# A real-input Fourier mixer computed on 129 of its 256 token frequencies, two column groups to a product

## The chip, the cores and the metric

The kernel runs on one core of a Trainium2 chip, in one launch. The metric is the device time of that launch in microseconds (us); what is compared is the median over runs. Six instruction streams share the work: TensorE (PE, with its weight loads PEld), VectorE (DVE), ScalarE (ACT), GpSimd (POOL) and the queue of SyncE (SP), which issues nearly all loads. They wait for each other on counting semaphores.

## The reference

Two transformer blocks over 256 tokens of width 2048, in float32. The change lies in the first block's mixer:

```python
def fourier_mix(h):
    B, L, D = h.shape
    hg = h.astype(F32).reshape(B, L, FNET_GROUPS, FNET_GROUP_DIM)   # 8 groups of 256 columns
    return jnp.fft.fftn(hg, axes=(1, 3)).real.reshape(B, L, D).astype(h.dtype)

# first block (c, x, weights given; rms_norm divides by the root of the mean square)
sh1, sc1, g1, sh2, sc2, g2 = jnp.split((silu(c) @ w_mod + b_mod)[:, None, :], 6, axis=-1)
h = rms_norm(x, norm_g[0]) * (1 + sc1) + sh1
x = x + g1 * rms_norm(fourier_mix(h) @ fnet_w_out, norm_g[1])
x = x + g2 * rms_norm(sqrelu_mlp(modulate(rms_norm(x, norm_g[2]), sh2, sc2), w_mlp_in, w_mlp_out), norm_g[3])
# then a second block with three kinds of attention, a memory of 256 tokens (w_mem_kv) and another MLP
```

Each group is a two-dimensional transform over 256 tokens and 256 columns, of which only the real part is kept.

## The kernel before, in words

Products are made in fp32r tiles, with each operand split into a high and a low part ("hi", "lo"), three matmuls for each product: hi x hi, hi x lo, lo x hi. Weights come in chunks of 512 KB; ScalarE copies a chunk to `wh` (`hi_static`, L1082), VectorE subtracts that from the raw chunk for the low part (`lo_static`, L1527), and TensorE multiplies (`T_chunk`, `N_chunk`).

SP loads in one written order into a ring of slots (`raw`, twelve, later four more places and two in `raw_u`): 32 tiles of `sc1`, then for each of 16 chunks of `w_mem_kv` two tiles of `sh1`, then 32 tiles of `g1` with the first four `fnet_w_out` chunks among the last of them, then the other 28 chunks each with a tile of `sc2`, and so on. A load waits in SP's queue until its slot's last user is done, and all later loads wait behind it. Two kinds of user matter here. A modulation tile is used by TensorE in `mod_rows` (L586, four tiles at a time) or by VectorE in `gemv` (L1552, one tile); tiles 4 to 7 of `g1` are VectorE's. A chunk is used up when its matmuls are done (`chunk_used`). The first load into `raw_u` waits for the eighth `p_lo`.

The mixer has three steps.

* `dft_tokens(g)`: the token transform, eight groups of twelve matmuls of 512 columns (256 cosine, 256 sine), for groups 0 to 5 before the memory's product, group 6 after its fourth chunk, group 7 after all of it. ScalarE copies the result to `praw` (`tok_out`, L1140).
* `p_hi(g)`, `p_lo(g)`: the results are scaled by `a1` (cosine) and `na1` = -`a1` (sine), split into hi and lo, `pdft` having room for two groups; the first frequency gets the shift's part (`p_lo_first`).
* `dft_features(g)`: the transform over columns, 24 matmuls of 256 columns. `fm_hi` (ScalarE) and `fm_lo` (VectorE) take it from PSUM into `xt`. Between these products TensorE makes `mod_rows` for tiles 8 to 24 of `g1` (`G1_ROWS_AT`), one stage of four tiles after each of the groups 1 to 5; VectorE makes the sums of `g1` tiles 6 and 7 behind `p_lo(1)` (`G1_AT`).

After that TensorE multiplies by `fnet_w_out`: four column groups g of eight chunks i (32 chunks in all). After chunk (0, 4) it makes `gate_rows` (L722), the sum of `g1` over its partitions. VectorE multiplies that in two halves by `norm_g[1]` (`gate`, L1718), after chunk (0, 6) and after (1, 1); the norm's row lies in the one tile `slot`, which POOL fills again (`side_gain`, L419) once the first half is used.

Of the kernel before, what the change touches and what calls it, by code (L numbers as in the profile page):

```python
# [27 lines left out]
F32 = mybir.dt.float32  # L28
# [6 lines left out]
P = 128  # L35
# [12 lines left out]
MODN = KT * D // MODC  # L48

# [22 lines left out]
def program(nc, x, c, w_mod, b_mod, norm_g, w_mlp_in, w_mlp_out, fnet_w_out, mem, attn_g, w_in, gla_w2, gla_b,  # L72
# [3 lines left out]
    with ctx:  # L76
# [19 lines left out]
        def const(name, shape, dt, size=4):  # L96
# [27 lines left out]
        praw = at("praw", [P, 2, HALVES, D], F32, O_U)  # L124
# [11 lines left out]
                                        for i, n in enumerate(("qg", "kg", "bg", "eg", "qd", "kd", "soff")))  # L136
# [29 lines left out]
        siluc, a1, na1, s1, a2, s2, vtmp = (const(n, [P, KT], F32)  # L166
                                            for n in ("siluc", "a1", "na1", "s1", "a2", "s2", "vtmp"))
# [3 lines left out]
        dc = const("dc", [P, 2], F32)  # L171
# [28 lines left out]
        G_ML2 = G_WO + GQ  # L200

# [95 lines left out]
        def _(sp):  # L297
            def load(cc, view):
# [107 lines left out]
        def _(pool):  # L406
# [27 lines left out]
            pool.wait_ge(sem("dft_d"), 8)  # L434
# [53 lines left out]
        def _(pe):  # L488
# [127 lines left out]
            def dft_tokens(g, beside=None):  # L616
# [71 lines left out]
            def dft_features(g):  # L688
                pe.wait_ge(sem("p_lo"), g + 1)
                if g >= 2:  # L690
                    pe.wait_ge(sem("fm_lo"), g - 1)
                for dq in range(2):
                    o = ps[:, g % 2, dq * S:(dq + 1) * S]
                    for kt in range(2):
                        for part in range(2):
                            lhs = slice(part * S + dq * P, part * S + (dq + 1) * P)
                            mv_ = slice(part * S, (part + 1) * S)
                            start = dq == 0 and kt == 0 and part == 0
                            mm(o, dfth[:, kt, lhs], pdft[:, g % 2, kt, 0, mv_], start=start, stop=False, skip_group_check=True)
                            mm(o, dftl[:, kt, lhs], pdft[:, g % 2, kt, 0, mv_], start=False, stop=False, skip_group_check=True)  # L700
                            last = mm(o, dfth[:, kt, lhs], pdft[:, g % 2, kt, 1, mv_], start=False,
# [1602 lines left out]
```

## Time and profile before

| | |
|---|---|
| Median of three runs | 2141.73 us (2141.72 to 2143.09) |
| Profiled execution | 2140.67 us, of which the span of the profile is 2138.7 us |
| TensorE busy, weight loads | 98%, 83% of the span |
| VectorE, ScalarE, GpSimd busy | 62%, 46%, 2% |
| HBM read | 473.02 MB, 224 GB/s over the span |
| Token products (L625) | 96 matmuls, first at 34.8, last at 137.0 us |
| Feature products (L699, L700, L701) | 192 matmuls, 139.2 to 172.6 us |
| `fnet_w_out` chunks | from 172.7 to 265 us |

All times in views count from the start of the span. A line such as L586 is a line of the kernel before; "x16" counts instructions that were merged; what stands in brackets is the time that the engine stood idle before, and what ended it. The busy time of TensorE holds the overlap of pipelined matmuls: a matmul of 512 columns shows some 0.39 us, and the next starts 0.23 us after it.

### The profile page before, as it was taken

The numbers are of one execution on the slowest core, as the hardware profiler recorded it, in microseconds if no ns is written. First come the engines' busy times: TensorE is split into PE (matmuls) and PEld (weight loads), VectorE is DVE, ScalarE is ACT, GpSimd is POOL, SyncE is SP. The second block draws the span as 40 slices with busy tenths as digits, with TensorE's granted clock in tenths as the row PEclk, the third lists the DMA queues.
The fourth block names the chain that finished last, engine by engine and source line by source line (L and its number), as shares of the span: only waits on it lengthen the run. The fifth ranks groups of instructions, "written<-read, shape, count | busy, mean of one in ns | idle before, by whom it ended". The sixth has DMA issues, their size and how long they took to land.

```text
span 2138.7 us, 30220 instructions
## 1 busy us (share of the span) xinstructions
PE 2096.8 (98%) x11177; PEld 1764.5 (83%) x11177; DVE 1316.0 (62%) x1310; ACT 985.5 (46%) x1261; POOL 46.5 (2%) x71
## 2 busy tenths in 40 slices
PE   6899999999999999999999999999999999999999
PEld 3767878888888888887988888888888888888887
DVE  3878987656655655656767476555645655554553
ACT  4344355444344443434555567553434434343442
POOL 0010000000000000001100000000000000000000
PEclk9999999999999999999999999999999999999999
DMA  9999997677667667666665555566566656656654
GB/s 388 383 394 395 389 391 213 213 222 210 211 221 208 216 213 219 210 211 215 198 179 158 155 158 181 193 182 191 189 196 187 190 193 189 190 190 194 188 191 154
DMA packets 219374, 479.52 MB, mean 224 GB/s; under 512 B 14764, under 2 KB 15144, under 8 KB 218520
## 3 DMA queue, kind: packets, MB, share of 16 engines
q1 hardware_dynamic: 211956, 450.98, 65.1%
q0 software_dynamic: 6656, 26.21, 3.9%
q8 instruction: 60, 0.98, 0.2%
q10 hardware_dynamic: 676, 1.14, 0.1%
q14 instruction: 26, 0.21, 0.0%
HBM read 473.02 MB, written 5.25 MB: 224 GB/s over the span
## 4 chain that ended last, share of the span: by engine, by line
PE 89%; DVE 4%; DMA 3%; ACT 2%; issue 1%; SPq 1%; DVEq 0%; ACTq 0%
PE ps L537 46%; PE ps L499 21%; PE ps L504 11%; DVE acc L1552 2%; DMA raw<-in_w_mod_dram 1%; PE ps L521 1%; PE ps L523 1%; PE ps L522 1%; DMA raw<-in_w_mem_kv_dram 1%; PE ps L586 1%; PE ps L795 1%; PE ps L793 1%; PE ps L794 1%; PE ps L909 1%; PE ps L625 1%
## 5 line engine op out<-in xcount | busy, mean ns | idle before, releaser
L1527 DVE TENSOR_TENSOR wl<-raw,wh 128x1024 fp32r<-128x1024 f32 x684 | 808.2, 1222 | 314.1 <-ACT wh L1082 313.0
L1082 ACT ACTIVATE wh<-raw 128x1024 fp32r<-128x1024 f32 x684 | 696.7, 1054 | 522.4 <-DMA raw<-in_w_down_dram 161.9
L499 PE MATMUL ps<-xt,wh 128*128 128x512 f32 x1984 | 623.4, 395 | 1.6 <-DVE xt L1766 0.8
L537 PE MATMUL ps<-wh,u 128*128 128x512 f32 x2176 | 584.7, 389 | 1.0 <-DVE u L2052 0.6
L537 PEld LDWEIGHTS ps<-wh,u 128*128 128x128 f32 x2176 | 407.4, 188 | 85.8 <-DVE u L2052 1.0
L504 PEld LDWEIGHTS ps<-xt,wl 128*128 128x128 f32 x1984 | 372.7, 188 | 88.0
L504 PE MATMUL ps<-xt,wl 128*128 128x256 f32 x1984 | 389.7, 278 | 0.0
L537 PE MATMUL ps<-wl,u 128*128 128x512 f32 x1088 | 335.2, 389 | 0.0
L499 PEld LDWEIGHTS ps<-xt,wh 128*128 128x128 f32 x1984 | 302.5, 189 | 4.0 <-issue 2.5
L537 PE MATMUL ps<-wh,xt 128*128 128x512 f32 x960 | 269.1, 394 | 4.1 <-DVE wl L1527 2.8
L537 PEld LDWEIGHTS ps<-wl,u 128*128 128x128 f32 x1088 | 204.2, 188 | 42.4
L537 PEld LDWEIGHTS ps<-wh,xt 128*128 128x128 f32 x960 | 177.6, 188 | 43.8 <-issue 4.7
L537 PE MATMUL ps<-wl,xt 128*128 128x512 f32 x464 | 143.3, 390 | 0.0
L1816 DVE TENSOR_TENSOR tmp<-ps,tmp 128x1024 f32<-128x1024 f32 x30 | 36.7, 1225 | 160.9 <-ACT tmp L1271 160.9
L1271 ACT ACTIVATE tmp<-ps 128x1024 f32<-128x1024 f32 x30 | 30.8, 1027 | 184.5 <-PE ps L504 184.5
L1552 DVE SCALAR_TENSOR_TENSOR acc<-raw,siluc,acc 128x1024 f32<-128x1024 f32 x78 | 100.2, 1285 | 14.0 <-DMA raw<-in_w_mod_dram 10.6
L537 PEld LDWEIGHTS ps<-wl,xt 128*128 128x128 f32 x464 | 87.1, 188 | 18.6
L521 PE MATMUL ps<-xt,wh 128*128 128x256 f32 x256 | 73.5, 287 | 8.3 <-DVE wl L1527 7.1
L522 PE MATMUL ps<-xt,wh 128*128 128x256 f32 x256 | 72.4, 283 | 0.0
L523 PE MATMUL ps<-xt,wl 128*128 128x256 f32 x256 | 72.4, 283 | 0.0
L1273 ACT ACTIVATE u<-tmp 128x1024 f32 (+1 forms) x30 | 31.8, 1060 | 79.6 <-DVE tmp L1818 79.6
L1318 ACT ACTIVATE tmp<-y 128x512 f32 (+1 forms) x30 | 18.7, 624 | 96.7 <-DVE y L1900 68.3
(298 smaller groups left out, 1383.2 us busy)
## 6 DMA issues: line engine op xcount, KB each, us to landing
raw<-in_w_mod_dram SPq DMA_DIRECT2D x144, 512.0 KB, 9.8
raw<-in_w_mlp_in_dram SPq DMA_DIRECT2D x128, 512.0 KB, 3.8
raw<-in_w_mlp_out_dram SPq DMA_DIRECT2D x128, 512.0 KB, 4.8
raw<-in_w_up_dram SPq DMA_DIRECT2D x128, 512.0 KB, 3.8
raw<-in_w_down_dram SPq DMA_DIRECT2D x128, 512.0 KB, 3.7
raw<-in_w_in_dram SPq DMA_DIRECT2D x96, 512.0 KB, 3.8
slot<-in_w_mod_dram POOLq DMA_DIRECT2D x32, 512.0 KB, 5.2
raw<-in_w_out_dram SPq DMA_DIRECT2D x32, 512.0 KB, 3.7
```

What stands on the lines that cost most here:

```text
L499: mm(ps[:, 4 * par + j, :], wh[:, at, t, j * P:(j + 1) * P], flat(xt[:, kt, :, :]), start=kt == 0, stop=kt == KT - 1, skip_group_check=True)
L504: return mm(ps[:, 4 * par + j, 0:S], wl[:, s, t, j * P:(j + 1) * P], xt[:, kt, 0, :], start=False, stop=kt == KT - 1, skip_group_check=True)
L521: mm(o, a, xt[:, kt, 0, :], start=first and j % 2 == 0, stop=False, skip_group_check=True)
L522: mm(o, a, xt[:, kt, 1, :], start=False, stop=False, skip_group_check=True)
L523: last = mm(o, b, xt[:, kt, 0, :], start=False, stop=end, skip_group_check=True)
L537: last = mm(o, act[:, kt, z, half * P:(half + 1) * P], w, start=kt == 0 and n == 0, stop=kt == KT - 1 and n == 2, skip_group_check=True)
L1082: A(flat(wh[:, i, :, :]), tile_at(landed[0]), ACT.Copy).then_inc(sem("w_hi"), 1)
L1271: A(tmp[:, :, :], ps[:, b0:b0 + 4, S:2 * S], ACT.Copy).then_inc(sem("up_lo"), 1)
L1273: A(u[:, bass.ds(p * 8 + 4 * e, 4), 0, :], tmp[:, :, :], ACT.Copy).then_inc(sem("u_hi"), 1)
L1527: V.tensor_tensor(flat(low_at(s)), tile_at(s), flat(wh[:, i, :, :]).bitcast(F32), ALU.subtract).then_inc(sem("w_lo"), 1)
L1552: V.scalar_tensor_tensor(out=t, in0=tile_at(s), scalar=siluc[:, kt:kt + 1], in1=t, op0=ALU.mult, op1=ALU.add).then_inc(mod_used(mod_c(c0, ...
L1816: V.tensor_tensor(tmp[:, :, :], ps[:, b0:b0 + 4, 0:S], tmp[:, :, :], ALU.add).then_inc(sem("evacuated"), 1)
```

## The change

The input is real, so token frequency 256 - k is the conjugate of frequency k. Only frequencies 0 to 128 are computed (`NF` = 129; the matmul takes 130 of each half so that its width is even). Two groups g make one pair q: `pdft` holds 258 cosine columns (2 x 129) and 254 sine columns (2 x 127, the first and last sine being zero), and `dft_features(q)` makes 24 matmuls for a pair of groups instead of 24 for each. The even part (from cosines) and the odd part (from sines) lie side by side in a bank; the negated `na1` is gone, since the results are formed as difference (frequencies 1 to 127) and as sum, written backwards (129 to 255). ScalarE copies the odd part and the two outer columns (`fm_parts`), VectorE makes the two sums into `praw` (`fm_sum`), and `fm_hi`, `fm_lo` split a pair's result of 1024 columns. Both first pairs are prepared ahead. `mod_rows` for `g1` come after pairs 1, 2 and three times after pair 3. `raw_u` and `side_gain` wait for the last `fm_lo`, since `praw` now holds results until then. `gate_rows` moves from behind chunk (0, 4) to (0, 6), and the gate's halves from (0, 6) and (1, 1) to (1, 0) and (1, 1).


```diff
+NF = S // 2 + 1
+PAIRS = 4
...
-        praw = at("praw", [P, 2, HALVES, D], F32, O_U)
+        praw = at("praw", [P, 2, 2, 2 * PAIRS, S], F32, O_U)
...
+        def freqs(t):
+
+            return t.rearrange("p (c n) -> p c n", c=2)
+
+        def cos_part(q, dt, z, g):
+            return pdft[:, q % 2, dt, z, g * NF:(g + 1) * NF]
+
+        def sin_part(q, dt, z, g):
+            return pdft[:, q % 2, dt, z, 2 * NF + g * (NF - 2):2 * NF + (g + 1) * (NF - 2)]
+
+        def pair_bank(q):
+            return 6 * (q % 2)
+
+        def fm(q):
+
+            return praw[:, :, 1, 2 * q:2 * q + 2, :].rearrange("p d g n -> p g d n")
+
+        def fmq(q):
+
+            return praw[:, :, 0, 2 * q:2 * q + 2, 1:NF - 1].rearrange("p d g n -> p g d n")
+
+        def turned_rows(q, z):
+            return xt[:, 4 * q:4 * q + 4, z, :].rearrange("p (g d) n -> p g d n", g=2)
+
+        def even_sums(q, cols):
+
+            return ps[:, pair_bank(q):pair_bank(q) + 2, 0:2 * NF].rearrange("p d (g n) -> p g d n", g=2)[:, :, :, cols]
...
-                    sp.wait_ge(sem("p_lo"), 8)
+                    sp.wait_ge(sem("fm_lo"), PAIRS)
...
-            pool.wait_ge(sem("dft_d"), 8)
+            pool.wait_ge(sem("fm_lo"), PAIRS)
...
-                    o = ps[:, tok_bank(g) + dt, :]
+                    o = freqs(ps[:, tok_bank(g) + dt, 0:2 * (NF + 1)])
                     d0 = (2 * g + dt) * P
                     for half in range(HALVES):
                         for z, t in ((0, dfth), (0, dftl), (1, dfth)):
-                            last = mm(o, xn[:, z, half, d0:d0 + P], t[:, half, :], start=half == 0 and z == 0 and t is dfth,
+                            last = mm(o, xn[:, z, half, d0:d0 + P], freqs(t[:, half, :])[:, :, 0:NF + 1], start=half == 0 and z == 0 and t is dfth,
...
-            def dft_features(g):
-                pe.wait_ge(sem("p_lo"), g + 1)
-                if g >= 2:
-                    pe.wait_ge(sem("fm_lo"), g - 1)
+            def dft_features(q):
+
+                pe.wait_ge(sem("p_lo"), q + 1)
+                if q >= 2:
+                    pe.wait_ge(sem("fm_sum"), q - 1)
                 for dq in range(2):
-                    o = ps[:, g % 2, dq * S:(dq + 1) * S]
+                    o = ps[:, pair_bank(q) + dq, :]
                     for kt in range(2):
                         for part in range(2):
                             lhs = slice(part * S + dq * P, part * S + (dq + 1) * P)
-                            mv_ = slice(part * S, (part + 1) * S)
-                            start = dq == 0 and kt == 0 and part == 0
-                            mm(o, dfth[:, kt, lhs], pdft[:, g % 2, kt, 0, mv_], start=start, stop=False, skip_group_check=True)
-                            mm(o, dftl[:, kt, lhs], pdft[:, g % 2, kt, 0, mv_], start=False, stop=False, skip_group_check=True)
-                            last = mm(o, dfth[:, kt, lhs], pdft[:, g % 2, kt, 1, mv_], start=False,
+                            cols = slice(2 * NF, 2 * S) if part else slice(0, 2 * NF)
+                            start = kt == 0 and part == 0
+                            mm(o[:, cols], dfth[:, kt, lhs], pdft[:, q % 2, kt, 0, cols], start=start, stop=False, skip_group_check=True)
+                            mm(o[:, cols], dftl[:, kt, lhs], pdft[:, q % 2, kt, 0, cols], start=False, stop=False, skip_group_check=True)
+                            last = mm(o[:, cols], dfth[:, kt, lhs], pdft[:, q % 2, kt, 1, cols], start=False,
...
-            for g in range(8):
-                dft_features(g)
-                if g in G1_ROWS_AT:
-                    n = G1_ROWS_AT[g]
+            for q in range(PAIRS):
+                dft_features(q)
+                for n in G1_ROWS_AT[q]:
...
-                    if g == 0:
-                        pe.wait_ge(sem("fm_lo"), i + 1)
+                    if g == 0 and i % 2 == 0:
+                        pe.wait_ge(sem("fm_lo"), i // 2 + 1)
                     N_chunk(G_FN + g, i, xt, False, *early(CH * (G_FN + g) + i), fn_bank(g))
-                    if (g, i) == (0, 4):
+                    if (g, i) == (0, 6):
...
-                    last = A(praw[:, dt, :, g * S:(g + 1) * S], ps[:, b + dt, :].rearrange("p (a n) -> p a n", a=2), ACT.Copy)
+                    last = A(praw[:, dt, :, g, 0:NF], freqs(ps[:, b + dt, 0:2 * (NF + 1)])[:, :, 0:NF], ACT.Copy)
...
+            def p_hi(q):
+                if q == PAIRS - 1:
                     act.wait_ge(sem("tok_out"), 8)
-                if g == 0:
+                if q == 0:
                     act.wait_ge(sem("mk_spilled"), 16)
-                elif g >= 2:
-                    act.wait_ge(sem("dft_d"), g - 1)
-                for dt in range(2):
-                    kt = 2 * g + dt
-                    A(pdft[:, g % 2, dt, 0, 1:S], praw[:, dt, 0, g * S + 1:(g + 1) * S], ACT.Identity, scale=a1[:, kt:kt + 1])
-                    last = A(pdft[:, g % 2, dt, 0, S:2 * S], praw[:, dt, 1, g * S:(g + 1) * S], ACT.Identity, scale=na1[:, kt:kt + 1])
+                elif q >= 2:
+                    act.wait_ge(sem("dft_d"), q - 1)
+                for g in range(2):
+                    for dt in range(2):
+                        kt = 2 * (2 * q + g) + dt
+                        A(cos_part(q, dt, 0, g)[:, 1:NF], praw[:, dt, 0, 2 * q + g, 1:NF], ACT.Identity, scale=a1[:, kt:kt + 1])
+                        last = A(sin_part(q, dt, 0, g), praw[:, dt, 1, 2 * q + g, 1:NF - 1], ACT.Identity, scale=a1[:, kt:kt + 1])
                 last.then_inc(sem("p_hi"), 1)
...
+            def fm_parts(q):
+
+                act.wait_ge(sem("dft_d"), q + 1)
+                A(fm(q)[:, :, :, 0:NF:NF - 1], even_sums(q, slice(0, NF, NF - 1)), ACT.Copy)
+                A(fmq(q), ps[:, pair_bank(q):pair_bank(q) + 2, 2 * NF:2 * S].rearrange("p d (g n) -> p g d n", g=2),
+                  ACT.Copy).then_inc(sem("fm_part"), 1)
+
+            def fm_hi(q):
+
+                act.wait_ge(sem("fm_sum"), q + 1)
+                A(turned_rows(q, 0), fm(q), ACT.Copy).then_inc(sem("fm_hi"), 1)
 
             p_hi(0)
-            for g in range(8):
-                if g < 7:
-                    p_hi(g + 1)
-                if g == 0:
+            p_hi(1)
+            for q in range(PAIRS):
+                if q == 0:
                     tok_out(7)
-                if g == 6:
+                fm_parts(q)
+                if q + 2 < PAIRS:
+                    p_hi(q + 2)
+                if q == PAIRS - 1:
...
+            def p_lo_rest(q):
+                dve.wait_ge(sem("p_hi"), q + 1)
+                for g in range(2):
+                    for dt in range(2):
+                        kt = 2 * (2 * q + g) + dt
+                        for out_, hi_, in_ in ((cos_part(q, dt, 1, g)[:, 1:NF], cos_part(q, dt, 0, g)[:, 1:NF], praw[:, dt, 0, 2 * q + g, 1:NF]),
+                                               (sin_part(q, dt, 1, g), sin_part(q, dt, 0, g), praw[:, dt, 1, 2 * q + g, 1:NF - 1])):
+                            V.scalar_tensor_tensor(out=out_, in0=in_, scalar=a1[:, kt:kt + 1], in1=hi_.bitcast(F32),
+                                                   op0=ALU.mult, op1=ALU.subtract)
...
             p_lo_rest(0)
+            p_lo_rest(1)
             dve.wait_ge(sem("mod_mm"), 2)
             V.tensor_scalar(s1[:, :], ps[:, 1, 0:KT], float(S), None, ALU.mult).then_inc(sem("mod_out"), 1)
             dve.wait_ge(sem("mod_out"), 2)
             p_lo_first(0)
+            p_lo_first(1)
...
+            def fm_sum(q):
+
+                dve.wait_ge(sem("fm_part"), q + 1)
+                t = fm(q)
+                V.tensor_tensor(t[:, :, :, 1:NF - 1], even_sums(q, slice(1, NF - 1)), fmq(q), ALU.subtract)
+                V.tensor_tensor(t[:, :, :, S - 1:NF - 1:-1], even_sums(q, slice(1, NF - 1)), fmq(q),
+                                ALU.add).then_inc(sem("fm_sum"), 1)
+
+            def fm_lo(q):
+                dve.wait_ge(sem("fm_hi"), q + 1)
+                V.tensor_tensor(turned_rows(q, 1), fm(q), turned_rows(q, 0).bitcast(F32), ALU.subtract).then_inc(sem("fm_lo"), 1)
...
+            for q in range(PAIRS):
+                fm_sum(q)
+                if q + 2 < PAIRS:
+                    p_lo_rest(q + 2)
+                    p_lo_first(q + 2)
+                for n in G1_AT[q]:
                     gemv("g1", C_G1, n, 0)
...
-                    if (g, i) in ((0, 6), (1, 1)):
-                        gate(0, (4, 6), 0, (g,))
+                    if (g, i) in ((1, 0), (1, 1)):
+                        gate(0, (4, 6), 0, (i,))
...
-G1_ROWS_AT = {1: 8, 2: 12, 3: 16, 4: 20, 5: 24}
-G1_AT = [(6, 7), (), (), (), (), (), (), ()]
+G1_ROWS_AT = [(), (8,), (12,), (16, 20, 24)]
+G1_AT = [(6, 7), (), (), ()]
```

## Rows read from the trace of the kernel before

**Rows 1.** The page: TensorE's busy time, and what the DMA moved in 40 slices.
```profile
PE 2096.8 (98%) x11177; PEld 1764.5 (83%) x11177; DVE 1316.0 (62%) x1310; ACT 985.5 (46%) x1261; POOL 46.5 (2%) x71
...
GB/s 388 383 394 395 389 391 213 213 222 210 211 221 208 216 213 219 210 211 215 198 179 158 155 158 181 193 182 191 189 196 187 190 193 189 190 190 194 188 191 154
```

**Rows 2.** Stages: busy us of PE, PEld, DVE, ACT, POOL; clock, DMA share, GB/s.
```profile
90.00:96.00 6.00, 6.00 (x51) 5.91 (x50) 5.78 (x6) 2.03 (x3) 0.00 (x0) 1.00 0.87 288
140.00:168.00 28.00, 27.93 (x229) 20.03 (x228) 20.52 (x55) 13.62 (x31) 0.00 (x0) 1.00 1.03 408
280.00:300.00 20.00, 19.11 (x147) 13.98 (x140) 11.78 (x16) 11.80 (x24) 0.00 (x0) 1.00 1.02 388
```

**Rows 3.** The chain that ended last, 125 to 345 us: shares, and one load.
```profile
by line: PE ps L537 34.8%; DVE acc L1552 11.0%; PE ps L586 5.1%; DMA raw<-in_w_mlp_in_dram 4.8%; PE ps L699 4.1%; issue 4.0%; PE ps L499 3.8%; PE ps L700 3.5%; PE ps L701 3.5%; PE ps L521 2.3%; DVE h L1749 2.2%; PE ps L522 2.2%; PE ps L523 
...
287.17 10.59 DMA raw<-in_w_mlp_in_dram
```

**Rows 4.** Tile raw, 89.6 to 90.2 us: SP's loads and their time to landing.
```profile
L310 SPq DMA_DIRECT2D raw<-in_w_mod_dram x2: 328/385/442, 89.7 to 90.1; - x2
...
DMA to landing us min/median/max: 3.7/4.1/4.6
```

**Rows 5.** SP's waits, 130 to 175, then 175 to 300 us: total, times, longest.
```profile
SPq L310 <- PE ps L586: 21.5, 5, 8.0
...
SPq L310 <- PE ps L537: 56.0, 29, 5.3
```

**Rows 6.** TensorE in order of time: start, duration, line; idle before and releaser.
```profile
63.15 0.36 PE L521 MATMUL ps<-xt,wh 128*128 128x256 f32 x1 [1.81 <-DVE wl L1527]
...
79.06 0.28 PE L523 MATMUL ps<-xt,wl 128*128 128x256 f32 x1
79.18 0.40 PE L625 MATMUL ps<-dfth,xn 128*128 128x512 f32 x1
...
81.93 0.28 PE L521 MATMUL ps<-xt,wh 128*128 128x256 f32 x1
```

**Rows 7.** The chain, 1200 to 1260 us: products of plain f32 tiles, 256 columns.
```profile
1240.21 3.45 PE ps L953 x16
```

**Rows 8.** ScalarE in order of time: first pieces, and the first `fnet_w_out` chunk.
```profile
131.11 0.51 ACT L1180 ACTIVATE pdft<-praw,a 128x255 fp32r<-128x255 f32 x1
131.53 0.49 ACT L1181 ACTIVATE pdft<-praw,na 128x256 fp32r<-128x256 f32 x1
...
167.50 1.06 ACT L1082 ACTIVATE wh<-raw 128x1024 fp32r<-128x1024 f32 x1 [0.35 <-DMA raw<-in_fnet_w_out_dram]
```

**Rows 9.** TensorE in order of time: starts of `fnet_w_out` chunks 0, 4 and 10.
```profile
172.69 0.62 PE L537 MATMUL ps<-wh,xt 128*128 128x512 f32 x2
...
185.20 0.70 PE L537 MATMUL ps<-wh,xt 128*128 128x512 f32 x2 [1.29 <-DVE wl_u L1527]
...
204.62 1.07 PE L537 MATMUL ps<-wh,xt 128*128 128x512 f32 x4
```

**Rows 10.** VectorE in order of time: pieces, two sums, the gate's two halves.
```profile
132.92 0.48 DVE L1662 SCALAR_TENSOR_TENSOR pdft<-praw,a,pdft 128x255 fp32r<-128x255 f32 x1 [2.01 <-ACT pdft L1181]
...
134.71 0.46 DVE L1671 TENSOR_SCALAR dc<-praw,a,s 128x1 f32<-128x1 f32 x2
...
140.42 2.67 DVE L1552 SCALAR_TENSOR_TENSOR acc<-raw,siluc,acc 128x1024 f32<-128x1024 f32 x2
...
191.66 1.23 DVE L1718 TENSOR_TENSOR acc<-ps,slot 128x1024 f32<-128x1024 f32 x1 [0.74 <-PE ps L722]
...
200.34 1.23 DVE L1718 TENSOR_TENSOR acc<-ps,slot 128x1024 f32<-128x1024 f32 x1 [0.34 <-DMA slot<-in_norm_g_dram]
```

**Rows 11.** Issue to landing: raw 141.9-143.2 and 156.9-157.2, raw_u 169.0-169.8.
```profile
DMA to landing us min/median/max: 10.5/11.3/11.5
...
DMA to landing us min/median/max: 9.2/9.2/9.2
...
DMA to landing us min/median/max: 7.1/7.1/7.1
```

More of the change, by code:

```diff
@@ L165, in program @@
         silu32 = const("silu32", [P, KT, QP], F32)
-        siluc, a1, na1, s1, a2, s2, vtmp = (const(n, [P, KT], F32)
-                                            for n in ("siluc", "a1", "na1", "s1", "a2", "s2", "vtmp"))
+        siluc, a1, s1, a2, s2, vtmp = (const(n, [P, KT], F32) for n in ("siluc", "a1", "s1", "a2", "s2", "vtmp"))
         ssq = const("ssq", [P, HALVES, 4], F32)
@@ L170, in program @@
         dg = const("dg", [P, HALVES, P], F32)
-        dc = const("dc", [P, 2], F32)
+        dc = const("dc", [P, 4], F32)
         mx, nmx, sm, rs = (const(n, [P, 8], F32) for n in ("mx", "nmx", "sm", "rs"))
@@ L1652, in _ @@
                     link(V.tensor_scalar(vtmp[:, :], vtmp[:, :], 1.0, None, ALU.add))
-                    link(V.tensor_tensor(a1[:, :], v("ng0", KT), vtmp[:, :], ALU.mult))
-                    V.tensor_scalar(na1[:, :], a1[:, :], -1.0, None, ALU.mult).then_inc(sem("a1_ready"), 1)
+                    V.tensor_tensor(a1[:, :], v("ng0", KT), vtmp[:, :], ALU.mult).then_inc(sem("a1_ready"), 1)
+                    dve.wait_ge(sem("a1_ready"), 1)
             dve.wait_ge(sem("acc0_seeded"), 32)
-            def p_lo_rest(g):
-                dve.wait_ge(sem("p_hi"), g + 1)
-                for dt in range(2):
-                    kt = 2 * g + dt
-                    for w, o, n, t in ((0, 1, S, a1), (1, 0, S, na1)):
-                        V.scalar_tensor_tensor(out=pdft[:, g % 2, dt, 1, w * S + o:w * S + n], in0=praw[:, dt, w, g * S + o:g * S + n],
-                                               scalar=t[:, kt:kt + 1], in1=pdft[:, g % 2, dt, 0, w * S + o:w * S + n].bitcast(F32),
-                                               op0=ALU.mult, op1=ALU.subtract)
@@ L1666, in p_lo_first @@
-            def p_lo_first(g):
-                if g:
-                    dve.wait_ge(sem("p_lo"), g)
-                for dt in range(2):
-                    kt = 2 * g + dt
-                    last = V.tensor_scalar(dc[:, dt:dt + 1], praw[:, dt, 0, g * S:g * S + 1], a1[:, kt:kt + 1],
-                                           s1[:, kt:kt + 1], ALU.mult, ALU.add)
-                link(last)
-                hi0, lo0 = (pdft[:, g % 2, :, z, 0:1].rearrange("p a b -> p (a b)") for z in range(2))
-                link(V.tensor_copy(hi0, dc[:, :]))
-                V.tensor_tensor(lo0, dc[:, :], hi0.bitcast(F32), ALU.subtract).then_inc(sem("p_lo"), 1)
@@ L1678, in p_lo @@
-            def p_lo(g):
-                p_lo_rest(g)
-                p_lo_first(g)
+            def p_lo_rest(q):
[7 more added lines that the diff above has]
+                                                   op0=ALU.mult, op1=ALU.subtract)
@@ new lines, in p_lo_first @@
+            def p_lo_first(q):
+                if q:
+                    dve.wait_ge(sem("p_lo"), q)
+                for dt in range(2):
+                    for g in range(2):
+                        kt = 2 * (2 * q + g) + dt
+                        last = V.tensor_scalar(dc[:, 2 * dt + g:2 * dt + g + 1], praw[:, dt, 0, 2 * q + g, 0:1], a1[:, kt:kt + 1],
+                                               s1[:, kt:kt + 1], ALU.mult, ALU.add)
+                link(last)
+                hi0, lo0 = (pdft[:, q % 2, :, z, 0:2 * NF].rearrange("p d (g n) -> p d g n", g=2)[:, :, :, 0] for z in range(2))
+                dc0 = dc[:, :].rearrange("p (d g) -> p d g", d=2)
+                link(V.tensor_copy(hi0, dc0))
+                V.tensor_tensor(lo0, dc0, hi0.bitcast(F32), ALU.subtract).then_inc(sem("p_lo"), 1)
@@ L1686, in _ @@
             p_lo_first(0)
+            p_lo_first(1)
             gemv("g1", C_G1, 4, 0)
             gemv("g1", C_G1, 5, 0)
-            def fm_lo(g):
-                dve.wait_ge(sem("fm_hi"), g + 1)
-                V.tensor_tensor(xt[:, 2 * g:2 * g + 2, 1, :], ps[:, g % 2, :].rearrange("p (a b) -> p a b", a=2),
-                                xt[:, 2 * g:2 * g + 2, 0, :].bitcast(F32), ALU.subtract).then_inc(sem("fm_lo"), 1)
-            for g in range(8):
-                if g < 7:
-                    p_lo(g + 1)
-                for n in G1_AT[g]:
+            def fm_sum(q):
[13 more added lines that the diff above has]
+                for n in G1_AT[q]:
                     gemv("g1", C_G1, n, 0)
-                if g == 3:
+                if q == 2:
                     fold("g1", C_G1, 0, 0, 2)
-                if g == 7:
+                if q == PAIRS - 1:
                     lo_static(CH * G_FN)
-                fm_lo(g)
+                fm_lo(q)
             for i in range(1, AHEAD):
```

10 lines of the change are left out of this document (2 added, 8 removed).

## Prediction

> **What bounds the kernel now.** I read the page's busy times first. TensorE is busy 98% of the span [rows 1], which reads as a kernel bound by TensorE from end to end. The page's GB/s slices deny that for the first sixth: 383 to 395 there, about half of it later [rows 1]. The changed work lies from 35 to 173 us, inside that part. The stage table puts its rate at 408 GB/s from 140 to 168 us and 388 from 280 to 300, with the sixteen engines' share at 1.02 to 1.03 [rows 2]. One load is 512 KB, so at 407 GB/s loads follow each other every 1.29 us. The exception is 90 to 96 us: 288 GB/s, share 0.87 [rows 2].
>
> The chain of waits, asked for 125 to 345 us, gives TensorE most of the shares, but ends this part with a load that was 10.59 us on its way [rows 3]: a full queue, for loads into a nearly empty one took 3.7 to 4.6 us [rows 4]. So this part is a stream of loads at its ceiling, and TensorE's time counts only where it delays the *issue* of a load until the stream runs dry. SP's own waits show where that can be: from 130 to 175 us on the modulation rows (L586, 21.5 us), from 175 to 300 us on the chunks' products (L537, 56.0 us) [rows 5].
>
> **Token product.** 96 matmuls of 512 columns become 260 columns. The twelve of group 6 stand from 79.18 to 81.93 us, 0.229 us each; a neighbour of 256 columns is followed after 0.12 us [rows 6]. TensorE saves 96 x 0.11 = 10.5 us. For groups 0 to 5 that is hidden: TensorE stands behind them anyway, 1.81 us for a low part [rows 6]. Group 7 is followed by stages that other engines bound (below). Group 6 does not hide it: two chunks and the next modulation rows follow back to back, SP waits for those rows until 89.7 us, and its load then lands after only 3.7 us [rows 4]; that is the dry spell of [rows 2]. 12 x 0.11 = 1.3 us earlier there refills the stream 1.3 us earlier, and what follows is paced by landings: **-1.3 us**. At worst 0, if another use holds that issue; at best -1.4, each of the twelve at 0.11.
>
> **Feature products.** 8 x 24 matmuls of 256 columns become 4 x 24 of 258 or 254: 96 x 0.12 = 11.5 us less TensorE time. The trace has no product of fp32r tiles narrower than 256 columns. The floor for 254 is 0.12 us; the ceiling I take from plain f32 at 256 columns, 16 in 3.45 us or 0.216 each [rows 7], which is +1.1 us for a pair's twelve sine matmuls. I take 0.12, the row of the same tile type at almost the same width, and keep the rest for the range. Whatever TensorE saves here, the first `fnet_w_out` chunk lands only at 167.50 us, where ScalarE waits for it [rows 8]; conversion 1.06 and low part 1.2 us follow, so TensorE can start on it at 169.8 us, 2.9 earlier than the 172.7 at which it does now, right behind the last feature product [rows 9].
>
> **Smaller vector pieces, and what waits behind them.** ScalarE's 256-element pieces start 0.42 us apart and its 1024-element ones take 1.06 [rows 8], so a 128-element piece is about 0.30. On VectorE four pieces of 256 and `s1` (0.2) fill 132.92 to 134.71, 0.40 each, and two of 1024 take 2.67 [rows 10], so one of 128 is about 0.26. Eight such pieces make 2.4 and 2.1 us a pair. The evacuation grows: two sums of 0.61 (half a 1024-element one), a split copy of 0.6, and a 1024-element copy and subtraction. All of that lies beside the stream, except through order. VectorE now does both first pairs, then tiles 4 and 5 of `g1`, `fm_sum(0)`, pair 2, and only then tiles 6 and 7. From 131.1 us on: sixteen ScalarE pieces to 135.9, the last eight low parts to 138.1, `s1` and two first-columns (each four of 0.23 [rows 10] and 0.4) to 140.9, tiles 4 and 5 to 143.4. Product 0 can start at 139.5 and ends at 142.4, its copy at 143.1, pair 2's ScalarE pieces at 145.5, low parts 147.7, first columns 149.0, tile 6 at 150.2. Before, tile 6 was done at about 141.7 [rows 10]. SP's load behind it goes out 8.2 us later, and every load queues behind that one. The loads issued there took 10.5 to 11.5 us to land [rows 11], into a nearly empty queue 3.7 to 4.6 [rows 4]. Slack about 7.2: **+1.0 us** of dry stream. Bounds: 0 to +2.2 (slow sine products delay pair 2 by 1.1).
>
> The Trainium skill (DMA: Bandwidth & Descriptors, Anatomy of one DMA) fits a lone transfer as about 2.0 us plus its bytes over 436 GB/s, an estimate of 3.2 us for 512 KB; the trace's shortest is 3.7 [rows 4], so the measurement decides. By that page this term would be 0.1 and the sum 0.9 us lower.
>
> `mod_rows` 16, 20 and 24 move behind the last product. Pair 3 is ready at about 157.3, its product at 160.2, `mod_rows` 16 ends at 162.1, where it ended at 157.0 while such stages alternated with products. The load behind took 9.2 us [rows 11], slack 5.3: just covered, 0 to +1.5. SP's wait for `p_lo` becomes one for `fm_lo`, which now stands behind the first chunk on ScalarE: 167.5 + 1.06 + 1.05 + 1.2 = 170.9 against 169.7; that load took 7.1 us to land [rows 11], slack 3: 0. POOL's `side_gain` moves from the last product to the same semaphore, some 2 us earlier than 172.7; nobody waits there: 0.
>
> **The gate's two halves.** They stood at (0,6) and (1,1), now at (1,0) and (1,1). The second needs `slot` refilled: POOL issues that after the first half, and the second half waited 0.34 us for it to land. Halves therefore start at least 8.7 us apart, as at 191.66 and 200.34 [rows 10]; three low parts and three sums (7.0 us) filled that. Now one of each (2.3 us) does: VectorE stands 5 us. TensorE comes 2.6 us early to this point (its chunk 4, which waits for a low part, at 182.6 instead of 185.20 [rows 9], since VectorE's row of low parts and sums also begins 2.6 to 2.9 earlier); `gate_rows`, now behind chunk 6, end at about 193.8, the first half starts at 194.4, the second at 203.1, chunk 10's low part is there at 205.5. Before, TensorE began chunk 10 at 204.6 [rows 9]. So +0.9, and `y_block(0)` behind it in VectorE's order makes it +1.3. From there TensorE paces SP [rows 5], and it has no idle time left in which to catch up: **+1.3 us**. Bounds: 0 (VectorE ahead again before TensorE needs it) to +3.5, TensorE's whole gap.
>
> Sum: -1.3 + 1.0 + 1.3 = +1.0. The profiled execution took 2140.67 us (span 2138.7 and 2.0 around it), the median of the runs is 2141.73, 1.06 more; the sum, made against the profiled one, is put on the median: **2142.7 us**.
>
> **Rivals.** *TensorE's time comes through (faster).* For it: L699 to L701 hold 11% of the chain [rows 3]. If neither stream nor gate takes it back, the end moves by the 2.9 us of the earlier start and 1.3: 2137.5 us. Against it: [rows 2]. The Trainium skill (Perfetto Trace Analysis, Identifying the Most-Contended Engine) has one optimise the engine with the highest occupancy first and judges TensorE by its weight loads; over the span that would be TensorE, and its 22 us less would count; in this stage [rows 2] make it the DMA.
> *No losses:* late issues are covered and VectorE recovers: -1.3, 2140.4 us. It decides from tile 6 being done before 149.2 us.
> *Late modulation (slower).* If the sine products run at 0.216, pair 2 and `mod_rows` 16 come 1.1 to 2.2 us later, uncovered: +2.2, so 2144.9; with `mod_rows` 16 two later still, or the whole gap at the gate, about 2147. It decides from `mod_rows` 16 ending past 162.4 us.
>
> **How the numbers follow.** About 0.2%, 4.3 us, is what a measurement of this kernel can tell from no change. Forecast 0.50; no losses 0.20; late modulation 0.22, a bit over half of it past +4.3; TensorE through 0.08, about half past -4.3. With a little of the forecast's tail: faster 0.05, same 0.80, slower 0.15. The range, 2139.3 to 2147.0, takes in the no-loss case and most of the slow one; it leaves out TensorE's case and the far end of the slow one.
>
> **What would show it.** Token matmuls 0.12 apart; SP's load of 89.7 out by about 88.4; a stage around 150 us under 400 GB/s; the second L1718 waiting some 5 us for `slot`, and a TensorE gap of 3 us behind it. A stream that holds 408 GB/s to 168 us and no wait for `slot` would refute both losses; sine products more than 0.12 apart speak for the slow case. I am wrong if the load that went out at 287.17 us [rows 3] goes out more than 4 us away from there.

## The result, and the profile after

The changed kernel takes 2149.73 us (median of eight runs, 2147.44 to 2152.55) against 2141.72 before: the ratio is 1.0036, 95% interval 1.0025 to 1.0047. Run again in another group, unaltered, it gave 1.0033 (1.0021 to 1.0045). Forecast were 2142.7 and a range to 2147.0: by these ratios the change is dearer by 7 to 8 us, not by 1.

The first profile is of the longest of the eight runs, 2152.55 us. Two lines of its page answer to [rows 1]: TensorE's busy time, and what the DMA moved.

```profile
PE 2083.1 (97%) x11081; PEld 1756.1 (82%) x11081; DVE 1315.4 (61%) x1305; ACT 980.0 (46%) x1265; POOL 46.5 (2%) x71
...
GB/s 387 388 355 388 346 389 243 218 213 218 211 216 214 207 222 214 216 213 216 197 177 158 155 160 167 206 182 188 192 195 187 190 192 193 186 192 191 191 189 156
```

TensorE works 13.7 us less and the kernel is longer. The third and the fifth slice of what the DMA moved, 394 and 389 GB/s before, are at 355 and 346. The stage table (columns as in [rows 2]) shows the two places:

```profile
140.00:150.00 10.00, 9.25 (x60) 7.61 (x59) 7.19 (x18) 5.75 (x18) 1.01 (x2) 0.76 0.94 376
150.00:160.00 10.00, 6.21 (x45) 4.57 (x46) 9.76 (x25) 2.66 (x7) 0.00 (x0) 0.92 0.69 228
...
210.00:220.00 10.00, 5.80 (x14) 4.57 (x15) 8.31 (x9) 3.73 (x4) 0.00 (x0) 0.66 0.65 249
```

From 140 to 168 us the stream ran at 408 GB/s [rows 2]; now it falls to 228 from 150 to 160, while VectorE is the busy engine there (9.76 of 10 us), and to 249 from 210 to 220 (393 before), where TensorE works 5.80 of 10 us at a mean granted clock of 0.66. These are the two "dry stretches" of what follows. VectorE in order of time has a cause for each:

```profile
140.66 2.67 DVE L1591 SCALAR_TENSOR_TENSOR acc<-raw,siluc,acc 128x1024 f32<-128x1024 f32 x2
...
150.51 2.67 DVE L1591 SCALAR_TENSOR_TENSOR acc<-raw,siluc,acc 128x1024 f32<-128x1024 f32 x2
...
201.38 1.23 DVE L1767 TENSOR_TENSOR acc<-ps,slot 128x1024 f32<-128x1024 f32 x1 [1.51 <-PE ps L751]
202.63 1.22 DVE L1566 TENSOR_TENSOR wl<-raw,wh 128x1024 fp32r<-128x1024 f32 x1
203.78 1.28 DVE L1591 SCALAR_TENSOR_TENSOR acc<-raw,siluc,acc 128x1024 f32<-128x1024 f32 x1
211.66 1.22 DVE L1767 TENSOR_TENSOR acc<-ps,slot 128x1024 f32<-128x1024 f32 x1 [6.61 <-DMA slot<-in_norm_g_dram]
```

The first two rows are tiles 4 and 5, then 6 and 7 of `g1`: tile 6 is used at 151.8 us, ten later than before [rows 10], and tiles 4 and 5 come five later, for which this is the row of the kernel before:

```profile
135.48 2.67 DVE L1552 SCALAR_TENSOR_TENSOR acc<-raw,siluc,acc 128x1024 f32<-128x1024 f32 x2
```

SP's next loads wait for that. Its waits for these sums up to 180 us (total, times, longest), after and before:

```profile
SPq L339 <- DVE acc L1591: 18.4, 10, 8.1
```

```profile
SPq L310 <- DVE acc L1552: 9.6, 10, 4.0
```

The last row of VectorE is the gate's second half, with 6.61 us of standing for `slot` (0.34 in [rows 10]). TensorE behind it, and SP's waits from 196 to 225 us:

```profile
214.20 1.22 PE L566 MATMUL ps<-wh,xt 128*128 128x512 f32 x2 [4.69 <-DVE wl L1566]
215.21 1.05 PE L566 MATMUL ps<-wl,xt 128*128 128x512 f32 x2
```

```profile
SPq L339 <- PE ps L566: 22.0, 6, 9.3
```

TensorE stands 4.69 us, then runs at half speed (1.2 instead of 2.4 GHz). SP waits for chunks six times, 9.3 us at the longest; before it was eleven times and at most 1.8, for about the same total, from this row of the kernel before:

```profile
SPq L310 <- PE ps L537: 20.1, 11, 1.8
```

So TensorE's stand is a stand of SP, and with it of the stream.

### The profile page after: what moved, and what is told of

Same layout as the page of the kernel before. It is cut to its first block, busy times and chain, and to the rows that moved or that the text cites. A ratio compares the mean times of both kernels' runs of the same rounds, so it can differ in the third digit from the quotient of the medians.

```text
span 2150.6 us, 30020 instructions
## 1 busy us (share of the span) xinstructions
PE 2083.1 (97%) x11081; PEld 1756.1 (82%) x11081; DVE 1315.4 (61%) x1305; ACT 980.0 (46%) x1265; POOL 46.5 (2%) x71
## 4 chain that ended last, share of the span: by engine, by line
PE 87%; DVE 4%; DMA 4%; ACT 3%; issue 1%; SPq 1%; DVEq 0%; ACTq 0%
PE ps L566 46%; PE ps L528 21%; PE ps L533 10%; DMA raw<-in_w_mod_dram 2%; DVE acc L1591 2%; PE ps L550 1%; PE ps L552 1%; PE ps L551 1%; DMA raw<-in_w_mem_kv_dram 1%; DMA raw<-in_fnet_w_out_dram 1%; PE ps L824 1%; PE ps L822 1%; PE ps L823 1%; PE ps L938 1%; DVE wl L1566 1%
## 5 line engine op out<-in xcount | busy, mean ns | idle before, releaser
L550 PE MATMUL ps<-xt,wh 128*128 128x256 f32 x256 | 74.9, 292 | 10.5 <-DVE wl L1566 9.2
```

Source lines behind the costliest of these rows:

```text
L550: mm(o, a, xt[:, kt, 0, :], start=first and j % 2 == 0, stop=False, skip_group_check=True)
```

## The experiments

The theory after this result, "two orders": what costs are tiles 6 and 7 of `g1` behind the third pair on VectorE, and the halves of the gate too close to each other. Rivals: the late modulation stages (the prediction's slow case), and TensorE's clock. Each ratio is to the kernel before, run in the same group.

**One order mended at a time, then both.** `gate_rows` (first pair of lines) and the gate put back:

```diff
-                    if (g, i) == (0, 6):
+                    if (g, i) == (0, 4):
...
-                    if (g, i) in ((1, 0), (1, 1)):
-                        gate(0, (4, 6), 0, (i,))
+                    if (g, i) in ((0, 6), (1, 1)):
+                        gate(0, (4, 6), 0, (g,))
```

> The changed kernel with gate_rows behind chunk (0, 4) and the gate's halves behind (0, 6) and (1, 1), as before the change; all else as changed. Theory (two orders: the gate's new place and VectorE's tiles 6 and 7 of g1 behind pair 2): the 6.61 us in which VectorE waits for slot falls under 1 us, TensorE's gap of 4.69 us at 214.2 us and the half-speed stretch behind it go, and the time comes 4 to 7 us below that of the changed kernel, to 2143 to 2146 us; the late load behind tile 6 stays. Rival (late modulation: mod_rows 16 behind the last pair sets all that follows): the gate's wait is only slack that the late stream left, and the time stays within 1.5 us of 2149.7.

Measured 2142.16 us, ratio to before 0.9999 (0.9990 to 1.0008): all of the loss is gone, a little more than was expected. The stream behind the gate is whole, and the first dry stretch has stayed:

```profile
150.00:160.00 10.00, 6.86 (x49) 5.22 (x48) 9.93 (x23) 2.66 (x4) 0.00 (x0) 0.88 0.89 304
...
210.00:220.00 10.00, 10.00 (x46) 8.29 (x45) 10.00 (x9) 3.98 (x4) 0.00 (x0) 1.00 1.04 398
```

Tiles 6 and 7 early:

```diff
             gemv("g1", C_G1, 5, 0)
+            gemv("g1", C_G1, 6, 0)
+            gemv("g1", C_G1, 7, 0)
...
-G1_AT = [(6, 7), (), (), ()]
+G1_AT = [(), (), (), ()]
```

> The changed kernel with VectorE's tiles 6 and 7 of g1 right behind tiles 4 and 5, ahead of the first fm_sum; the gate as changed. Theory (two orders): the load behind tile 6 goes out at about 144.6 us and not at 151.57, the dry stretch from 150 to 160 us (228 GB/s) goes back above 380, the first fnet_w_out chunk lands some 4 to 5 us earlier than 172.4, and the time falls by 2 to 5 us, to 2145 to 2148; the gate's stall stays. Rival (late modulation): the stream runs dry at mod_rows 16 instead, the first chunk lands at 171 us or later, and the time stays within 1.5 us of 2149.7.

Measured 2146.52 us, 1.0021 (1.0012 to 1.0030): 2.6 to 3.2 us of the loss. Stages 150 to 160 and 160 to 170 us come to 360 and 347 GB/s, less than expected; that the late `mod_rows` 16 keeps them short fits the run with that stage moved, below. The gate's stall stays, with VectorE standing 6.07 us and TensorE 4.15:

```profile
208.76 1.22 PE L566 MATMUL ps<-wh,xt 128*128 128x512 f32 x2 [4.15 <-DVE wl L1566]
```

> The changed kernel with both: tiles 6 and 7 early and the gate back. Theory (two orders): 2140 to 2142.5 us, at or a little under the kernel before, since the two losses were all that the change cost. Rival (late modulation): 2145 us or more, with a dry stretch between 160 and 172 us. Rival (clock: the stretches at half speed behind TensorE's idle times are a loss of their own): 2143 to 2145, with half-speed stretches left at 139 and 159 us.

Measured 2141.93 us, 0.9997 (0.9987 to 1.0006). With the gate in its old place, the early tiles bring only 0.2 us in the median. Late modulation as the main cause is out (it asked for 2145 or more), and so is the clock as a loss of its own (2143 to 2145).

**Each order put on the kernel before.** The reverse of the gate's diff:

> The kernel before with the gate's rows behind chunk (0, 6) and its halves behind (1, 0) and (1, 1), nothing of the transform changed. Theory (two orders): VectorE waits 5 to 7 us for slot at the second half, TensorE stands 3 to 5 us and goes on at half speed, and the time is 3 to 7 us above the kernel before. Rival (the gate's stall came from the late stream of the changed kernel): at most 1.3 us above it.

Measured 2144.53 us, 1.0012 (1.0002 to 1.0021): some 2.6 us, a third of what the same move costs in the changed kernel, and below the expected 3 to 7. The interval (0.4 to 4.5 us) holds the rival's 1.3 as well as the theory's 3 and does not decide between them. The rows fit the smaller price: `slot` landed 5.8 us after POOL's issue, VectorE stood 3.71 us, TensorE 1.79, and its clock did not fall.

```profile
204.83 1.23 DVE L1718 TENSOR_TENSOR acc<-ps,slot 128x1024 f32<-128x1024 f32 x1 [3.71 <-DMA slot<-in_norm_g_dram]
...
207.37 0.73 PE L537 MATMUL ps<-wh,xt 128*128 128x512 f32 x2 [1.79 <-DVE wl L1527]
```

The tiles' move, two groups later:

```diff
-G1_AT = [(6, 7), (), (), (), (), (), (), ()]
+G1_AT = [(), (), (6, 7), (), (), (), (), ()]
```

> The kernel before with VectorE's tiles 6 and 7 of g1 behind p_lo(3) and not behind p_lo(1): tile 6 done at about 151.2 us, near the 151.6 of the changed kernel. Theory: the stream runs dry between 150 and 160 us (below 330 GB/s) and the first chunk lands 3 to 4 us late, at about 171 us, but TensorE needs it only at 169.8 in its low part and 172.7 in its products, so that 1 to 1.5 us reach the chunks, and 0.5 to 2 us the time. Rival (a late load is as dear as it is late beyond its slack, as the prediction has it): the stream loses 1.3 us and the time nothing measurable.

Measured 2145.03 us, 1.0014 (1.0005 to 1.0023), some 3.0 us: dearer than the rival said, and in the median than the theory. Six of its runs lie from 2143.8 to 2145.0, five from 2147.1 to 2147.6, and the profile is of one of the latter (2147.50):

```profile
150.00:160.00 10.00, 7.22 (x61) 5.03 (x64) 9.63 (x23) 4.37 (x10) 0.00 (x0) 0.99 0.71 236
```

The first chunk's conversion starts at 173.64 us instead of 167.50, and TensorE's first chunk 6.2 us late. The cover of 2.9 us for TensorE did not help, because its own `mod_rows` ahead of that chunk wait for the same late loads (2.78 us at 159.24). Tile 6 was done at 152.5 us here, later than in the changed kernel (151.8 and, in its second profile, 149.5), so this run does not price the change's own lateness.

**What at the gate costs.** Halves further apart, `gate_rows` and the first half left in their new places:

```diff
-                    if (g, i) in ((1, 0), (1, 1)):
-                        gate(0, (4, 6), 0, (i,))
+                    if (g, i) in ((1, 0), (1, 4)):
+                        gate(0, (4, 6), 0, (i // 4,))
```

> The changed kernel with the gate's second half moved on from (1, 1) to (1, 4), four pairs of a low part and a sum between the halves instead of one; gate_rows and the first half stay where the change put them. Theory (what costs is the distance between the halves, less than the refill of slot takes): no wait for slot over 0.5 us, no gap in TensorE, 2142 to 2144 us, all of what moving the gate back gave. Rival (it is the late first half, or gate_rows behind chunk (0, 6)): stays above 2147.

Measured 2143.32 us, 1.0005 (0.9996 to 1.0014). VectorE does not wait at all for the second half:

```profile
211.03 1.21 DVE L1767 TENSOR_TENSOR acc<-ps,slot 128x1024 f32<-128x1024 f32 x1
```

It is the distance between the halves, not the later first half; what is left to the kernel with the gate back, 0.0006, lies within the intervals. Then the clock, by small products that keep TensorE busy while it stands, 28 at first and 14 in a second run:

```diff
                     N_chunk(G_FN + g, i, xt, False, *early(CH * (G_FN + g) + i), fn_bank(g))
+                    if (g, i) == (1, 1):
+                        pe.wait_ge(sem("slot_used"), 1)
+                        keep_busy(28, 4)
```

> The changed kernel, and TensorE multiplies 28 small products of the identity (some 0.14 us each, 3.9 us in all) behind chunk (1, 1), into a PSUM bank that the gate's first half has freed, in the time in which it stands for the gate's second half. Nothing else is changed, and the products' result is used by nobody. Theory (two parts of the gate's price: the stand itself, and the clock that falls to half speed in it): the half-speed stretch behind the gap, where 512-column matmuls follow at 0.43 us for some 4 to 5 us, goes; the time falls by 1.5 to 2.5 us, to about 2147.5. Rival (the clock costs nothing, since the following chunks wait for VectorE anyway): within 0.7 us of the changed kernel.

Measured 2147.84 us, 1.0030 (1.0018 to 1.0042). The run could not tell: a product takes 0.22 us and not 0.14 (its records count double), and the filler ended 1.9 us after VectorE was ready (211.0 against 209.1).

> The changed kernel once more, unaltered, as the measure for the others of this group and for a second profile, since the first one was of the slowest of eight runs: 2148 to 2151 us, a wait of 5 to 7 us for slot and a gap of TensorE of 3.5 to 5 us behind it; the stretch from 150 to 160 us at 228 to 310 GB/s.

Measured 2147.92 us, a little under the expected 2148 to 2151; VectorE standing 5.78 us and TensorE 3.86 as expected. Its profile (2148.11 us) is nearer to the median than the first one, and it is used below as the second profile.

```profile
208.38 1.22 DVE L1767 TENSOR_TENSOR acc<-ps,slot 128x1024 f32<-128x1024 f32 x1 [5.78 <-DMA slot<-in_norm_g_dram]
...
210.91 0.73 PE L566 MATMUL ps<-wh,xt 128*128 128x512 f32 x2 [3.86 <-DVE wl L1566]
```

> The changed kernel with 14 products of the identity behind chunk (1, 1). The 28 of the run before took 6.2 us there, 0.22 each, and ended 1.9 us after VectorE was ready; 14 take 3.1 us and fit into the gap of 3.9 us. Theory (the clock's part of the gate's price is the 1.75 us by which the 16 matmuls behind the gap of the second profile ran long): no half-speed stretch behind the gap and 1.5 to 2 us less than the changed kernel, 2146 to 2146.5. Rival (VectorE or the stream limits the chunks behind the gap, so that a faster TensorE gets nothing): 2147.5 to 2148.5.

Measured 2147.87 us, 1.0025 (1.0015 to 1.0035). The half-speed stretch is gone: 512-column matmuls follow at 0.23 us at once.

```profile
206.41 3.29 PE L640 MATMUL ps<-ident 128*128 128x128 f32 x28
210.85 0.74 PE L566 MATMUL ps<-wh,xt 128*128 128x512 f32 x2 [1.15 <-DVE wl L1569]
211.43 0.63 PE L566 MATMUL ps<-wl,xt 128*128 128x512 f32 x2
```

The chunks are done at 271.26 us instead of 272.53, but the next stage waits 1.26 us for a load, and starts at 276.15 instead of 276.34. The theory of the clock is not borne out: the stream had been dried already, and takes back what TensorE gains. The two groups' intervals overlap, so a part of the clock's 1.75 us is not excluded.

**What is left to gain.** Both orders mended, and one more:

```diff
-G1_ROWS_AT = [(), (8,), (12,), (16, 20, 24)]
+G1_ROWS_AT = [(), (8,), (12, 16), (20, 24)]
```

> Both orders mended (tiles 6 and 7 early, the gate back) and mod_rows 16 ahead of the last feature product, 20 and 24 behind it. Theory (late modulation is what is left of the dry stream): GB/s from 160 to 170 us from 363 to above 385, the first fnet_w_out chunk lands about 1 us earlier than 167.97, and the time is 0 to 1.5 us below that of both orders alone, 2140.4 to 2142. Rival (TensorE's clock at half speed at the first chunk takes it): no difference from both orders alone.

Measured 2139.83 us, 0.9991 (0.9982 to 1.0000), the shortest median of all that leave nothing out: 396 GB/s from 150 to 160 us, 377 from 160 to 170 (above 385 was expected). The first chunk came 0.5 us earlier than with both orders alone, half of what was expected.

On that kernel, small products in TensorE's two idle stretches ahead of the first chunk:

```diff
+                    if n == 24:
+                        pe.wait_ge(sem("fm_sum"), 3)
+                        keep_busy(8, 0)
                     mod_rows("g1", C_G1, n, 2 if n < KT else 4)
+            keep_busy(14, 0)
```

> The kernel with both orders mended and mod_rows 16 ahead of the last product, with 8 products of the identity ahead of mod_rows 24 and 14 behind it, in TensorE's two idle stretches ahead of the first fnet_w_out chunk (2.12 and 2.73 us). Theory (the half-speed stretch from 170 to 175 us costs about 2 us, since from there TensorE paces to 263 us): no half-speed stretch there, the chunks end 1 to 2 us before 263.15, the time 1 to 2 us below the 2139.8 without filler. Rival (VectorE, busy 100% from there, paces the chunks): the same 2139 to 2140.5.

Measured 2140.99 us, 0.9996 (0.9987 to 1.0005): nothing gained. The clock stays up and the first chunk begins at 169.16 instead of 169.93, and then TensorE stands 2.11 us before the fifth chunk.

The narrower token products alone, on the kernel before, what they no longer compute being left out:

```diff
+                    n0 = S if g < 2 else 130
-                    o = ps[:, tok_bank(g) + dt, :]
+                    o = ps[:, tok_bank(g) + dt, :].rearrange("p (c n) -> p c n", c=2)[:, :, 0:n0]
...
```

> The kernel before; the token products of groups 2 to 7 compute 260 of their 512 columns (the rest of their results is left out, what follows works on what groups 0 and 1 left there). Theory: SP's load of 89.7 us goes out 0.7 to 1.3 us earlier, the first chunk lands about 1 us earlier, but TensorE is behind its feature products until 172.7 us anyway, so the time is within 0.8 us of the kernel before. Rival (the stream's gain comes through): 1.0 to 1.5 us faster.

Measured 2139.77 us, 0.9991 (0.9982 to 1.0000). The profile is on the rival's side: in the stage from 90 to 96 us the stream runs at 318 GB/s instead of 288 [rows 2], and the 1.1 us by which the first chunk comes earlier stays to the end. The interval, from no change to 3.9 us, does not part the theory's 0.8 from the rival's 1.0 to 1.5.

**All profiles side by side.** Two stages of the stream (GB/s), when ScalarE starts on the first chunk, when the chunks are done (the start of the sum behind them), when TensorE starts on the MLP's product that waits for the end of `xt`, and the profiled time, all in us:

| kernel | 150-160 | 210-220 | first chunk | chunks done | MLP | time |
|---|---|---|---|---|---|---|
| before | 408 | 393 | 167.50 | 264.92 | 321.24 | 2140.67 |
| changed | 228 | 249 | 172.70 | 276.82 | 333.30 | 2152.55 |
| changed again | 308 | 269 | 170.89 | 272.53 | 328.91 | 2148.11 |
| gate back | 304 | 398 | 170.41 | 265.87 | 323.00 | 2142.16 |
| tiles early | 360 | 227 | 168.63 | 271.25 | 327.83 | 2147.04 |
| both orders | 370 | 397 | 167.97 | 263.90 | 320.04 | 2139.19 |
| gate on before | 408 | 319 | 167.56 | 267.76 | 324.57 | 2144.03 |
| gate apart | 222 | 397 | 171.97 | 267.06 | 325.02 | 2144.30 |
| short filler | 354 | 254 | 169.01 | 271.26 | 328.65 | 2147.87 |
| long filler | 339 | 256 | 169.20 | 270.95 | 327.88 | 2147.10 |
| rows between | 396 | 398 | 167.47 | 263.15 | 318.87 | 2138.07 |
| with filler | 399 | 399 | 166.70 | 262.66 | 319.60 | 2138.81 |
| tokens alone | 409 | 395 | 166.41 | 263.85 | 319.83 | 2139.23 |
| late tiles, before | 236 | 391 | 173.64 | 271.06 | 328.06 | 2147.50 |

Row by row the last column differs from that of before by what the MLP column differs, to 0.3 us: all is decided ahead of the MLP. With one profile to a kernel the rows show this order of events, not the size of each effect. A loss of the stream from 150 to 160 us costs less in the changed kernel (gate back: 2.9 us late at the first chunk, 0.95 when the chunks are done; gate apart, with 222 GB/s, 4.5 and 2.1) than in the kernel before (late tiles, with 236 GB/s: 6.1 and 6.1). A loss at the gate comes through in full (gate on before: chunk 10, the first behind the gate's second half, 2.75 us late; 2.8 when the chunks are done; 3.3 at the MLP).

## Why the prediction was wrong, step by step

**What bounds the kernel** was right, and is the reason that it is slower: two dry stretches of the stream came out at the end, while 13.7 us less of TensorE bought at most the 1.9 us of the best runs (0.9991, with intervals up to 1.0000). Of the 22 us forecast for TensorE the rest does not show in its busy time, where matmuls at half speed count longer (0.42 us instead of 0.28, below). The Trainium skill (Perfetto Trace Analysis, Identifying the Most-Contended Engine), weighed as a rival, would have the engine with the highest occupancy optimised first; taken over the whole span that is TensorE, and for this stage the runs decide against it. "TensorE's time comes through" and "no losses" are out, and the load that was to tell, at 287.17 us before, goes out at 298.66. "Late modulation" named the right sign, and its conditions came true (0.21 us a matmul in product 0 and half of product 3, by the clock; `mod_rows` 16 past 162.4), but with both orders mended and that stage still late nothing is lost (0.9997).

Term by term the sum was -1.3 + 1.0 + 1.3. The runs give about -1.1 to -1.9 for the token product, 0.4 to 3.2 for VectorE's order and 5.1 to 7.9 for the gate (2.6 on the kernel before), by what else is changed beside them.

**Token product.** The 0.12 us between matmuls and the 1.3 us at group 6 held, the earlier issue not quite: TensorE now stood 5.49 us ahead of a chunk of the memory's product where it had stood 1.81 [rows 6], and then ran at half speed, which may be why that load is late; no run tries it:

```profile
63.25 0.55 PE L550 MATMUL ps<-xt,wh 128*128 128x256 f32 x1 [5.49 <-DVE wl L1566]
63.59 0.41 PE L551 MATMUL ps<-xt,wh 128*128 128x256 f32 x1
63.81 0.41 PE L552 MATMUL ps<-xt,wl 128*128 128x256 f32 x1
```

The load that went out at 89.7 us goes out at 89.2, not at 88.4. The term is right in sign and about in size: tokens alone gave 1.1 us at the first chunk and, by the ratio, 1.9 in the time.

**Feature products.** 254 columns cost 0.12 us as the floor said (151.12 to 151.24 below). What was not priced is that TensorE stands 3.07 us ahead of product 0, which then runs at half speed, 0.21 us a matmul, and takes 5.3 us instead of 2.9 (138.70 to 144.01, where product 1 begins):

```profile
138.70 0.58 PE L729 MATMUL ps<-pdft,dfth 128*128 128x258 f32 x1 [3.07 <-DVE pdft L1718]
139.08 0.42 PE L730 MATMUL ps<-pdft,dftl 128*128 128x258 f32 x1
139.29 0.42 PE L731 MATMUL ps<-pdft,dfth 128*128 128x258 f32 x1
...
151.12 0.29 PE L729 MATMUL ps<-pdft,dfth 128*128 128x254 f32 x1
151.24 0.28 PE L730 MATMUL ps<-pdft,dftl 128*128 128x254 f32 x1
```

**VectorE's order** was the right mechanism, mis-sized: +1.0 forecast; measured 2.6 to 3.2 with the gate moved (1.0033 and 1.0036 against 1.0021), 0.4 with the gate back (0.9999 against 0.9997), and 3.0 for late tiles on the kernel before. Tile 6 was done at 151.8 in the first profile, product 0's slow matmuls being part of that, but at 149.5 in the second, earlier than the forecast 150.2, and the stream fell there too (308 GB/s). What the forecast had wrong is the slack. It took the landing times of the full queue of before, 10.5 to 11.5 us [rows 11]; the loads that now went out last ahead of tile 6 landed after 7.0 to 8.3 us (issued at 142.0 and 143.3 us, in the second profile at 140.7 and 142.1). SP had already stood for tiles 4 and 5, whose five us of lateness the prediction reckons with in its times and prices at nothing. With 3.6 us for the load behind tile 6, and 3.7 in the second profile, the slack is 4.2 to 4.5 us, not 7.2, and the same sum gives 3.7 to 4.0, an estimate from these rows; the second profile's first chunk came 3.4 us late.

**`mod_rows` 16** end at about 165.1 instead of 162.1, since product 3 began after another stand and at half speed. Moving that stage ahead of product 3 brought 0.0006 more than both orders alone, within the intervals. The change of raw_u's wait was not tried by itself.

**The gate** is the step that failed: +1.3 forecast, 7.3 to 7.9 measured as the difference between the changed kernel (1.0033, 1.0036) and the one with the gate back (0.9999), and 5.1 with the tiles early (1.0021 against 0.9997). The prediction had the stand of VectorE right (5 us; 5.78 and 6.61) and that of TensorE nearly (3 us; 3.86 and 4.69). It then took off 2.6 us because TensorE was to arrive early. It did not: the fifth chunk started at 187.00 in the second profile (189.49 in the first), not at 182.6, and the gate's first half at 198.91 (201.38), not at 194.4. The first dry stretch had eaten the lead, but not it alone: with the tiles early, where the first chunk was only 1.1 us late, TensorE stood 5.22 us ahead of it and went on at half speed, the first half started at 196.47, and chunk 10 at 208.76 instead of the forecast 205.5 (210.91 and 214.20 in the changed kernel, 204.62 before).

Nor did `slot` take the 7.1 us of before: it took 8.7 and 7.8, and 5.8 where the gate alone was moved. Issue to landing in these three runs:

```profile
DMA to landing us min/median/max: 8.7/8.7/8.7
...
DMA to landing us min/median/max: 7.8/7.8/7.8
...
DMA to landing us min/median/max: 5.8/5.8/5.8
```

By the Trainium skill (DMA: Bandwidth & Descriptors, Anatomy of one DMA), whose fit is for transfers that GpSimd issues, as it does this one, 512 KB by themselves are an estimate of 3.2 us; the traces have 5.8 to 8.7, so the measurement decides. The prediction set the same fit against loads of SP, which that section is not about. That a stream running late makes `slot` slower is not borne out: with late tiles on the kernel before the first chunk came 6.1 us late and `slot` took 5.9 us, with the tiles early 1.1 us late and it took 8.1. In the three runs in which it took 5.8 to 6.0 (gate on before, late tiles, tokens alone) the loads that SP had issued some 5 us ahead of it took 8.0 to 9.1 us, in all others (6.9 to 8.7 for `slot`) 9.3 to 13.8, so that a fuller queue may be the reason; no run tries it, and this part stays open.

And a stand of TensorE is paid by the stream as well as by TensorE. The moves were priced one by one. On the kernel before, each costs some 2.6 to 3 us; in the changed kernel the tiles alone cost 0.4, the gate alone 5.1, and both together 7 to 8.

## What to carry to other kernels

Where loads run at their ceiling and each waits for the last user of its slot, price a moved instruction by the load that it releases, in a table of issue times against slack, and take the slack from the queue as the moves leave it, not as it was. Do it again with every lateness that the other moves bring, for a later stage may give back a part of it, or none. Between two uses of a single buffer keep at least the refill's time as the queue makes it in that place. When work is taken from an engine that is not the bound, look at what it does in the time that it gets: here it stood, its clock fell in several of these stands, and the stage behind found it slower.

## What was not expected of the hardware

* TensorE's granted clock fell from 2.4 to 1.2 GHz after stands of 2.11 to 5.49 us (at 72.67 and 63.25 us of the changed kernel): matmuls of 254 to 258 columns took 0.21 us each instead of 0.12 for 3 to 6 us. But the kernel before had a stand of 2.60 us (at 72.57 us) without a fall, and the mended kernel with filler one of 2.11 (at 182.96).
* One and the same load of 512 KB into `slot` took 5.8 to 8.7 us from issue to landing, in fourteen profiles.
* The changed kernel's runs spread over 2147 to 2154 us; the first and second profile differ by 1.8 us at the first chunk.
